# Strassen's scheme for the first layer's output matrix, with the weight sums on GpSimd

**Trace summary.** One profiled execution on the slowest core, in us unless ns is written; L12 is line 12 of the kernel. 1 busy time (PEld: TensorE's weight loads), 2 busy tenths in 40 slices (PEclk: granted clock), 3 DMA queues, 4 the chain that ended last, 5 costly groups with the idle time before them and its releaser, 6 DMA issues.

```text
span 1084.6 us, 12689 instructions
## 1 busy us (share of the span) xinstructions
PE 942.7 (87%) x5090; PEld 555.3 (51%) x5090; DVE 419.4 (39%) x714; ACT 256.1 (24%) x627; POOL 155.4 (14%) x107
## 2 busy tenths in 40 slices
PE   8999999999999999999999998956766666665956
PEld 6655655668888857544788854423221313131412
DVE  7979898835622123253633314221111102020201
ACT  3595978424421012222222020000000000000000
POOL 1776777830000000000000000000000000000000
PEclk9999999999999999999999999998797969798788
DMA  9444243252244446543234699999999999999997
GB/s 366 184 156 149 85 156 136 105 189 88 79 155 155 155 156 257 192 148 134 79 146 154 264 424 387 428 424 426 425 430 424 430 426 430 428 427 428 427 429 318
DMA packets 29121, 292.91 MB, mean 270 GB/s; under 512 B 7568, under 2 KB 8592, under 8 KB 10640
## 3 DMA queue, kind: packets, MB, share of 16 engines
q1 hardware_dynamic: 28928, 292.24, 66.4%
q10 hardware_dynamic: 144, 0.00, 0.0%
HBM read 291.18 MB, written 1.05 MB: 269 GB/s over the span
## 4 chain that ended last, share of the span: by engine, by line
PE 58%; DMA 29%; DVE 5%; issue 3%; ACT 2%; POOL 2%; SPq 0%; DVEq 0%; POOLq 0%; ACTq 0%
DMA mem<-in_experts 29%; PE psum L338 15%; PE psum L345 8%; PE psum L329 7%; PE psum L317 6%; PE psum L322 5%; PE psum L1553 3%; PE psum L1533 2%; PE psum L1570 1%; PE psum L1580 1%; PE psum L1903 1%; PE psum L826 1%; PE psum L890 1%; PE psum L1585 1%; PE psum L878 1%
## 5 line engine op out<-in xcount | busy, mean ns | idle before, releaser
L1553 PE MATMUL psum<-mem 128*32 128x512 f32 x1016 | 144.1, 699 | 82.3 <-DMA mem<-in_experts 82.2
L329 PE MATMUL psum<-mem,hT 128*128 128x512 f32 x288 | 126.3, 595 | 0.5 <-ACT mem L633 0.5
L1553 PEld LDWEIGHTS psum<-mem 128*32 128x32 f32 x1016 | 30.9, 118 | 176.6 <-DMA mem<-in_experts 111.2
L338 PE MATMUL psum<-hT,mem 128*128 128x256 f32 x512 | 115.2, 381 | 0.0
L338 PEld LDWEIGHTS psum<-hT,mem 128*128 128x128 f32 x512 | 95.6, 190 | 15.9 <-issue 2.9
L329 PEld LDWEIGHTS psum<-mem,hT 128*128 128x128 f32 x288 | 55.7, 196 | 64.5 <-issue 63.5
L338 PE MATMUL psum<-mem 128*128 128x256 f32 x320 | 69.7, 379 | 0.0
L317 PE MATMUL psum<-mem,hT 128*128 128x512 f32 x160 | 69.2, 592 | 0.0
L1713 DVE SCALAR_TENSOR_TENSOR mem<-mem,psum 128x512 f32<-128x512 f32 x8 | 5.5, 687 | 155.1 <-ACT mem L1455 155.1
L338 PEld LDWEIGHTS psum<-mem 128*128 128x128 f32 x320 | 60.6, 190 | 8.1
L345 PE MATMUL psum<-hT,mem 128*128 128x256 f32 x256 | 57.6, 382 | 0.0
(11 more groups left out here) (368 smaller groups left out, 1208.2 us busy)
## 6 DMA issues: line engine op xcount, KB each, us to landing
mem<-in_experts SPq DMA_DIRECT2D x87, 2048.0 KB, 35.6
mem<-in_front SPq DMA_DIRECT2D x39, 2048.0 KB, 7.8
mem<-in_experts SPq DMA_DIRECT2D x15, 1024.0 KB, 34.4
con<-in_constants SPq DMA_DIRECT2D x1, 1035.0 KB, 18.2
xn<-in_xT SPq DMA_DIRECT2D x2, 512.0 KB, 5.4
mem<-in_front SPq DMA_DIRECT2D x2, 512.0 KB, 7.3
mem<-in_front SPq DMA_DIRECT2D x1, 1024.0 KB, 10.0
mem<-in_ssm_b SPq DMA_DIRECT2D x2, 512.0 KB, 11.1
```

What stands on the lines that cost most here:

```text
L329: ins = pe.matmul(dst, tokens[:, k, i], w[:, k, :], start=(k == 0), stop=(k == KD - 1))
L338: ins = pe.matmul(dst[:, at:at + T], w[:, k, P * m:P * m + P], rhs[:, k, :], start=(k == 0), stop=(k == nk - 1))
L1553: ins = pe.matmul(banks[m // 2 % 2][32 * q:32 * q + 32, :], xgT[:, k, 32 * q:32 * q + 32], w[q][:, FF * kk:FF * kk + FF], start=(k == 0), ...
```

**Old kernel.**

| what | value |
|---|---|
| time, median of 3 runs | 1087.08 us (1085.91 to 1088.96) |
| span of the profiled execution | 1084.6 us |
| PE (TensorE matmul) busy | 942.7 us, 87% |
| DVE (VectorE) busy | 419.4 us, 39% |
| ACT (ScalarE) busy | 256.1 us, 24% |
| POOL (GpSimd) busy | 155.4 us, 14% |
| chain that ended last | PE 58%, DMA of the experts' weights 29% |
| `w_o` on TensorE (line 322) | 385.1 to 413.5 us, with 0.87 us of transposes inside |

**Computes.**

```python
m = jax.nn.sigmoid(r_s) * y_s + jax.nn.sigmoid(r_a) * y_a
x = (x.astype(f32) + m @ w_o[layer].astype(f32)).astype(x.dtype)   # (256 x 1024) @ (1024 x 1024)
```

**Change tried.**

`m` and `w_o` are cut into quarters, and the product is formed with seven quarter products instead of eight. GpSimd forms the four sums of weight quarters (128 x 2048 numbers each) once both units are in the ring. VectorE forms four sums and differences of quarters of `mT` behind the mix, and adds the products to the residual with their signs; ScalarE copies the first product out of PSUM, as it is needed three times. The transposes of the last four blocks of `xres` come before those of the first four, and `hf` takes its blocks in that order. The two semaphores for the state-space inputs are merged into one to make room for the new one.

```diff
                 pj.to_read(sp, last_fill[FRONT[n - SLOTS_BLOCKS][0]])
+                if FRONT[n - SLOTS_BLOCKS][0] == "wo0":
+                    sp.wait_ge(wo_sums.sem, 3)
...
-            pe.wait_ge(bt_in, 32)
+            pe.wait_ge(ssm_in, 64)
...
+            for name in ("wo0", "wo1"):
+                n = order[name]
+                pool.wait_ge(slot_loaded[n % SLOTS_BLOCKS], 16 * (n // SLOTS_BLOCKS + 1))
+            b11, b21, b12, b22 = (quarter_of_wo(n, half) for n in range(2) for half in range(2))
+            link(pool, pool.tensor_tensor(wo_sum1, b11, b12, ALU.add), wo_sums)
+            link(pool, pool.tensor_tensor(wo_sum2, wo_sum1, b22, ALU.add), wo_sums)
+            link(pool, pool.tensor_tensor(wo_sum4, wo_sum2, b21, ALU.add), wo_sums)
+            link(pool, pool.tensor_tensor(b12, b12, b22, ALU.add), wo_sums)
...
+            pj.to_read(act, PJ_WO)
+            pj.emptied(act.activation(first_product, pj.tile(PJ_WO)[:, :], ACT.Copy, scale=1.0 / 16), PJ_WO)
+            for n, (s, i, c) in enumerate(((2, 0, 0), (4, 1, 1), (5, 0, 1), (6, 1, 0))):
+                pj.after_read(act, PJ_WO + s)
...
-                project_part(pe, w, n % 2, pj.tile(s)[:, :], mT, range(4))
-                if n == 0:
-                    pe.wait_ge(m_done, 4)
-                pj.filled(project_part(pe, w, n % 2, pj.tile(s)[:, :], mT, range(4, KD)), s)
...
+                for k in range(4):
+                    ins = pe.matmul(pj.tile(s)[:, :], a[:, k, :], by_k(b)[:, k, :], start=(first and k == 0), stop=(k == 3),
+                                    skip_group_check=True)
+                pj.filled(ins, s)
...
+            unit_ready(pe, "wo0")
+            product(0, mT[:, 0:4, lower], b11, True)
+            pe.wait_ge(m_done, 7)
+            pe.wait_ge(wo_sums.sem, 2)
+            product(1, m_sum2, wo_sum2, True)
+            product(2, mT[:, 4:8, lower], b21, False)
+            product(3, m_diff1, wo_sum1, False)
+            pe.wait_ge(wo_sums.sem, 4)
+            product(4, m_diff3, b12, True)
+            pe.wait_ge(m_done, 8)
+            unit_ready(pe, "wo1")
+            product(5, m_diff4, b22, False)
+            product(6, mT[:, 4:8, upper_], wo_sum4, False)
...
+            dve.wait_ge(m_done, 4)
...
+                dve.tensor_tensor(dst, x, y, op).then_inc(m_done, 1)
+
+            difference(m_diff3, a11, a21, ALU.subtract)
+            dve.wait_ge(m_done, 5)
+            difference(m_sum2, m_diff3, a22, ALU.add)
+            difference(m_diff1, a21, a22, ALU.subtract)
+            dve.wait_ge(m_done, 6)
+            difference(m_diff4, a12, m_sum2, ALU.subtract)
...
+            pj.after_read(dve, PJ_WO)
+            dve.tensor_tensor(x12, x12, first_product, ALU.subtract)
+            mark(dve.tensor_tensor(x22, x22, first_product, ALU.subtract), dve1)
+            link(dve, dve.tensor_tensor(x21, x21, first_product, ALU.add), dve1)
+            add_product(1, x21, -1.0 / 16)
+            add_product(2, x11, 1.0 / 16)
+            add_product(3, x22, 1.0 / 16)
...
+            add_product(4, x22, -1.0 / 16)
+            add_product(5, x12, 1.0 / 16)
...
+            add_product(6, x21, 1.0 / 16)
```

More of the change, by code:

```diff
@@ L458, in build @@
         PJ_U, PJ_QKV, PJ_ATT, PJ_GLU, PJ_ZA, PJ_SO, PJ_AO, PJ_WO, PJ_END1 = (
-            0, 8, 34, 50, 58, 62, 66, 70, 74)
+            0, 8, 34, 50, 58, 62, 66, 70, 77)
         TP_X, TP_ATT, TP_END1 = 0, 1, 17
@@ L476, in build @@
                         + [("za", PJ_ZA + 3)]
-                        + [("ao", PJ_AO + 3)] + [(f"wo{n}", PJ_WO + 2 * n + 1) for n in range(2)]):
+                        + [("ao", PJ_AO + 3), ("wo0", PJ_WO + 2), ("wo1", PJ_WO + 5)]):
             last_fill[name] = s
-        con_in, con2_in, misc_in, bt_in, ct_in, xre_in = (sem(s) for s in (
-            "con_in", "con2_in", "misc_in", "bt_in", "ct_in", "xre_in"))
+        con_in, con2_in, misc_in, ssm_in, xre_in = (sem(s) for s in (
+            "con_in", "con2_in", "misc_in", "ssm_in", "xre_in"))
+        wo_sums = Signal(sem("wo_sums"))
         u_block_in = [sem(f"u_block{n}_in") for n in range(2)]
@@ L538, in build, with quarter_of_wo @@
         ATT_STEPS = HEADS
+        def quarter_of_wo(n, half):
+            at = 2048 * half
+            return ring[:, order[f"wo{n}"] % SLOTS_BLOCKS, at:at + 2048]
+        by_k = lambda ap: ap.rearrange("p (k n) -> p k n", k=4)
+        wo_sum1, wo_sum2, wo_sum4 = (area[:, 9728 + 2048 * n:11776 + 2048 * n] for n in range(3))
+        first_product = area[:, 15872:16384]
+        m_diff1, m_sum2, m_diff3, m_diff4 = (area[:, 16384 + 512 * n:16896 + 512 * n].rearrange("p (k t) -> p k t", k=4) for n in range(4))
         def heads_and_tile(a):
@@ L554, in sync_of_first_layer @@
             for n, dst in enumerate((BTr_, BTi_)):
-                sp.dma_start(dst, A["ssm_b"][n]).then_inc(bt_in, 16)
+                sp.dma_start(dst, A["ssm_b"][n]).then_inc(ssm_in, 16)
             load_unit(sp, 1)
             for n in range(2):
-                sp.dma_start(c_raw[n], A["ssm_c"][n]).then_inc(ct_in, 16)
+                sp.dma_start(c_raw[n], A["ssm_c"][n]).then_inc(ssm_in, 16)
             sp.dma_start(con[:, NCONST1:], A["constants"][:, NCONST1:]).then_inc(con2_in, 16)
@@ L582, in gpsimd_of_first_layer @@
         def gpsimd_of_first_layer(pool):
-            pool.wait_ge(ct_in, 32)
+            pool.wait_ge(ssm_in, 64)
             pool.wait_ge(prm_ready, 1)
@@ L750, in scalar_of_first_layer @@
             act.activation(rstd2, eps.to_broadcast([P, 2]), ACT.Sqrt)
-            for n in range(4):
-                i, c = n % 2, n // 2
-                pj.after_read(act, PJ_WO + n)
+            pj.to_read(act, PJ_WO)
+            pj.emptied(act.activation(first_product, pj.tile(PJ_WO)[:, :], ACT.Copy, scale=1.0 / 16), PJ_WO)
+            for n, (s, i, c) in enumerate(((2, 0, 0), (4, 1, 1), (5, 0, 1), (6, 1, 0))):
+                pj.after_read(act, PJ_WO + s)
                 ins = act.activation(square2[:, 512 * n:512 * n + 512], xres[:, i, 512 * c:512 * c + 512], ACT.Square, accum_out=ssq2[:, c, i:i + 1])
                 ins.then_inc(sq2_done, 1)
-                if n == 1:
+                if n == 2:
                     act.wait_ge(xT2_full, 1)
-                    for k in range(4):
+                    for k in range(4, 8):
                         act.activation(raw2[:, k, :], banks[4 + k // 2][:, 256 * (k % 2):256 * (k % 2) + 256], ACT.Copy,
@@ L936, in turn_x, with product @@
                 return ins
-            for n in range(4):
-                w = unit_ready(pe, f"wo{n // 2}")
+            def product(n, a, b, first):
                 s = PJ_WO + n
                 pj.to_fill(pe, s)
-                project_part(pe, w, n % 2, pj.tile(s)[:, :], mT, range(4))
-                if n == 0:
-                    pe.wait_ge(m_done, 4)
-                pj.filled(project_part(pe, w, n % 2, pj.tile(s)[:, :], mT, range(4, KD)), s)
[L946 to L952, removed]
+                for k in range(4):
+                    ins = pe.matmul(pj.tile(s)[:, :], a[:, k, :], by_k(b)[:, k, :], start=(first and k == 0), stop=(k == 3),
+                                    skip_group_check=True)
+                pj.filled(ins, s)
+            lower, upper_ = slice(0, P), slice(P, T)
+            b11, b21, b12, b22 = (quarter_of_wo(n, half) for n in range(2) for half in range(2))
+            unit_ready(pe, "wo0")
[11 more added lines that the diff above has]
+            product(6, mT[:, 4:8, upper_], wo_sum4, False)
+            pe.wait_ge(s_free.sem, ATT_STEPS)
+            for n in (4, 5):
+                pj.after_read(pe, PJ_WO + n)
             for i in range(2):
-                pj.after_read(pe, PJ_WO + 2 + i)
                 ins = turn_x(range(4, 8), i)
+            ins.then_inc(xT2_full, 1)
+            for n in (2, 6):
+                pj.after_read(pe, PJ_WO + n)
+            for i in range(2):
+                ins = turn_x(range(4), i)
             ins.then_inc(xT2_full, 1)
@@ L1215, in vector_of_first_layer, with difference @@
                                          op0=ALU.mult, op1=ALU.add).then_inc(m_done, 1)
+            dve.wait_ge(m_done, 4)
+            a11, a12, a21, a22 = (mT[:, k:k + 4, at:at + P] for at in (0, P) for k in (0, 4))
+            def difference(dst, x, y, op):
+                dve.tensor_tensor(dst, x, y, op).then_inc(m_done, 1)
[5 more added lines that the diff above has]
+            difference(m_diff4, a12, m_sum2, ALU.subtract)
             dve.wait_ge(par2_in, 112)
@@ L1223, in vector_of_first_layer, with add_product @@
             dve.wait_ge(xre_in, 16)
-            for n in range(4):
+            def add_product(n, x, scale):
                 s = PJ_WO + n
-                i, c = n % 2, slice(512 * (n // 2), 512 * (n // 2) + 512)
                 pj.to_read(dve, s)
-                pj.emptied(dve.scalar_tensor_tensor(out=xres[:, i, c], in0=pj.tile(s)[:, :], scalar=1.0 / 16, in1=xres[:, i, c],
```

(18 more changed lines are left out.)

**Estimate beforehand.** TensorE was taken to bound the kernel at the matrix. Saving 2.7 us if undisturbed, but GpSimd's sums delay VectorE and TensorE waits some 11 us: products end near 421 instead of 413.4, +8 us with the tail; 1095 us, range 1088.5 to 1099.

**Outcome.** The edit cost 0.96% of the run time.

The changed kernel takes 1098.24 us in the median of 4 runs (1095.73 to 1098.5); the kernel before took 1087.01 beside it (1085.91 to 1088.96). The ratio is 1.0096, 95% interval 1.0082 to 1.011: slower by about 11.2 us. The span of the profiled execution is 1096.5 us for 1084.6.

The account below looks back on a forecast made before the run.

Parts of the forecast that it names:

- a wait of some 11 us: TensorE, after its first quarter product (385 to 388.5), waits some 11 us more for VectorE's differences, ending near 400.
- the mix complete near 394 us: VectorE's end of the mix, held up by GpSimd's sums, comes near 394 us instead of 386.6.
- Its own rule: While GpSimd forms the weight sums, VectorE gets one SBUF operation through per GpSimd sum, each sum an estimated 4.6 us.
- The saving: In the matrix on TensorE, seven quarter products take 24.0 us for 27.5; left to itself the change gives 2.7 us.
- the moved transposes: Some transposes and scalings move behind the last product, which costs 0.5 to 1 us.
- One VectorE operation per GpSimd sum: During GpSimd's four weight sums, VectorE completes one SBUF operation per sum; differences end near 400 us.
- The length of a sum: A GpSimd weight sum of 2048 elements takes an estimated 4.6 us; the four last from about 379 to 398.
- The six products behind the wait: TensorE's remaining six quarter products take 20.6 us and end near 421 us instead of 413.4.
- 8 us: Net loss expected for the kernel, the later end of the products taken with what the tail costs: +8 us.
- The strongest way to the other side: VectorE and GpSimd interleave freely, differences are there at 389, kernel takes 1084.4 us; chance of faster 0.13.
- a shift here would reach the end nearly whole: From the matrix, waits run through TensorE to the experts and their weight stream, so a shift passes on nearly whole.

**Why the prediction was right, and where its terms were off.**

- **Main cause.** The four weight sums on GpSimd, 4.8 us each, run at the moment when VectorE must finish the mix and form its differences, and they stop its SBUF operations. TensorE therefore waits 11.4 us behind its first quarter product, and the kernel takes 1098.24 us for 1087.01. With the sums reduced to one column each, the stage from the first matmul of the matrix to the next layer falls from 39.8 us to 26.8, and the four differences from 10.97 us to 2.62. Foretold was a wait of some 11 us by this mechanism; that held.

- **The wait was right, one date on the way to it was not.** The prediction had the mix complete near 394 us; it was complete at 390.7. Its own rule says as much: the last two additions of the mix, ready at 382.4 and 385.9 us in the kernel before, meet the first and the second sum, which at its 4.6 us each end near 388, and the mix is done near 389. In the changed kernel the third and the fourth sum then held two of the differences, some 4.9 us each, and the other two followed in 1.3 us. The differences can't be complete before the last sum ends in either reading, so the wrong date of the mix left the wait as it was.

- **The saving was sized right.** Seven products for eight at 3.43 us each, less something for the moved transposes, were to give 2.7 us if nothing else interfered. With the sums reduced to one column the stage is 3.0 us shorter than the 29.8 us before.

- **One VectorE operation per GpSimd sum.** This was read from a two-column conversion early in the trace of before, which ended with the GpSimd sum it had met. That row has a single input. The same trace has a closer one just before it: an addition of 512 columns with both inputs in SBUF took 2.15 us, ending 0.55 us behind the GpSimd instruction it had met.

```profile
23.19 2.27 POOL L589 TENSOR_TENSOR mem<-mem 128x1024 f32<-128x1024 f32 x1 [22.74 <-DMA mem<-in_ssm_c]
...
23.86 2.15 DVE L1053 TENSOR_TENSOR mem<-mem 128x512 f32<-128x512 f32 x1
```

  The changed kernel shows the same beside the weight sums: additions of 0.69 us take 2.17 and 3.62 us, ending 0.5 to 0.6 us behind the sum they met, while an operation with one input in PSUM takes 0.69 us beside a running sum. Cutting each sum into four instructions with the same work brought the wait for the differences from 11.4 to 3.3 us and the kernel to 1092.9 us, so it is the length of one GpSimd instruction that counts and not the sharing of a rate. The Trainium skill's page "SBUF — State Buffer", section "Who interferes with whom", states a rule for it: a VectorE instruction with two SBUF inputs contends with a GpSimd instruction that reads SBUF, and one with at most one SBUF input, outside the two-port modes, does not. These traces agree, with 3.62 against 0.69 us. The two-column conversion, with one input, is outside the first half of that rule, and no trace shows the mode that it ran in.

- **The length of a sum.** 4.6 us was the estimate from sums of 512 and 1024 elements; 4.50 us undisturbed and 4.82 to 4.96 with VectorE slipping in between were measured. The Trainium skill's "GPSIMD Engine Reference", section "3.1 Elementwise — side-by-side cycle accounting", gives 4497 ns for such an addition of 2048 float32 per partition; the 4.50 us agree.

- **What the sum lacked: TensorE's clock.** The six products behind the wait were put at 20.6 us, at the speed of a busy TensorE; they took 22.9. The granted clock fell while TensorE stood and was 0.50, the lower level of 1.2 GHz, for the first four microseconds after, which cost about 2.1 us. The prediction had put this term at nothing. With this term 8 us become about 10, and the stage did lengthen by 10.0 us. The Trainium skill's "TensorE: Matmul & The Clock Gate", section "What's actually happening", names the two levels of 1.2 and 2.4 GHz; the trace shows both.

- **The last microsecond is open.** The forecast of 1095 us fell 3.2 us short of 1098.24, which is close to the upper end of its range, 1099. About 2 us of this is the clock in the matrix. The rest lies outside it: the kernel lost 11.2 us in the median and the stage 10.0 in the profile. The changed kernel's profiled execution enters the stage 1.2 us late already. Near 34 us its clock was at half for some 3 us, and 47 matmul instructions from 32.7 us on took 12.0 us for 10.3 in the kernel before. The kernel before with the sums added and read by nobody shows the same drop there; the changed kernel with its sums in pieces, and with its sums after the differences, does not. All three have the merged semaphores of the new start, so this start does not always bring the drop; whether it makes it likelier, and how often the drop falls into the timed runs, is not shown.

- **The strongest way to the other side failed.** The rival was that the engines interleave freely, with the differences there at 389 us and a kernel of 1084.4 us. In the changed kernel the third difference, the last that TensorE's second product needs, is there at 401.1 us. A later start of the sums does not cure it: with the sums put behind the differences nothing holds those any more and the four take 2.62 us, but the second product then waits 10.0 us for its weight sum, and the kernel takes 1097.69 us.

- **The whole delay passes on.** The stage's loss is still there when the experts' weights are first requested (616.80 for 605.66 us), and from about 710 us the stream of weights runs at 427 GB/s in both kernels. That a shift here would reach the end nearly whole was right.

**What to carry to other kernels.**

Before work is given to an idle GpSimd, look at what VectorE does in that stretch: each VectorE operation with all inputs in SBUF can wait for one whole GpSimd instruction, 3.6 us for a 0.7 us addition here, and 4.5 us for one of four columns. If it must be there, cut it into short instructions or place it where VectorE works from PSUM; cutting alone brought the loss from 11.2 to 5.2 us, each against the kernel before, measured beside it. And a scheme that trades a product for sums pays only if the sums are ready when TensorE needs them: here a product took 3.4 us, and one sum of weights 4.5.

**What the runs showed of the hardware that had not been expected.**

- The hold works in turns. The VectorE instruction that was held runs as the GpSimd instruction ends, GpSimd's next one is delayed by it (4.82 us for 4.50), and VectorE's next is held again. So VectorE got one held operation through per sum, whatever its size: 3.63 us for 512 columns, 4.47 us for 4 columns. A small operation delays GpSimd little: the sum behind the one of 4 columns took 4.52 us, and an operation of 8 columns (0.17 us) was let through between the two sums as well.
- The clock of TensorE dropped after a pause of only 2.0 to 2.1 us near 32 us in three of the six profiled executions and not in the others with the same pause: granted 0.50 from 34 to 36 us in the changed kernel, 1.00 in the kernel before. The windows of the changed kernel, 32 to 38 us, and last, the window of the kernel before from 34 us:

```profile
32.00:34.00 2.00, 1.58 (x6) 1.36 (x7) 1.97 (x2) 0.54 (x2) 2.00 (x2) 0.82 0.71 303
34.00:36.00 2.00, 2.00 (x7) 1.55 (x6) 1.93 (x3) 0.00 (x0) 1.92 (x2) 0.50 0.13 49
36.00:38.00 2.00, 2.00 (x9) 1.76 (x8) 1.90 (x6) 0.17 (x1) 0.78 (x2) 0.83 0.00 0
...
34.00:36.00 2.00, 2.00 (x11) 1.77 (x10) 1.93 (x3) 0.00 (x0) 1.92 (x2) 1.00 0.16 66
```
